# The last feature block's gates moved behind the first attention unit, and the first key product moved inside a transpose turn

### What is the reference?

```python
def reference(x, ...):
    h = layer_norm(x, ln_emb_g, ln_emb_b)
    proj = h @ w_in[i]
    u_s5, x_rg, g_rg, q, k, v, qi, ki, wi = jnp.split(proj, pts, axis=-1)
    y_s5 = s5_mixer(u_s5, ...)
    y_rg = rglru_mixer(x_rg, g_rg, ...)
    y_at = dsa_mixer(q, k, v, qi, ki, wi, positions)
    mix = jnp.concatenate([y_s5, y_rg, y_at], axis=-1) @ w_out[i]
    ...

def rglru_mixer(xr, gate, conv_w, conv_b, wa, ba, wx, bx, lam):
    xc = conv_b
    for k in range(RG_CONV):
        xc = xc + conv_w[k] * xpad[:, k:k + L]
    r = jax.nn.sigmoid(xc_blocks @ wa + ba)
    ig = jax.nn.sigmoid(xc_blocks @ wx + bx)
    log_a = -RG_C * r * jax.nn.softplus(-lam)
    a = jnp.exp(log_a)
    mult = jnp.sqrt(-jnp.expm1(2.0 * log_a))
    _, h = lax.associative_scan(_real_linear_combine, (a, mult * (ig * xc)), axis=1)
    return h * jax.nn.gelu(gate)

def dsa_mixer(q, k, v, qi, ki, wi, positions):
    # indexer scores choose 256 keys for each query; then
    logits = q . k_sel * att_scale
    probs = softmax(where(valid, logits, -inf))
    return probs @ v_sel
```

### What does the change do?

Six edits, in two groups. In the last feature block, the two gate products go to banks 2 and 3 in place of 4 and 5, and are issued by TensorE behind the transposes of unit 0 and the logits of unit 2. ScalarE's tanh and decays of that block follow the copies of unit 1; the roots of blocks 6 and 7 follow the copies of unit 2. GpSimd's last steps and VectorE's gate product of block 7 are reordered to suit. The transposed probabilities of the short units go to `causal` and `short_low`, two mask buffers, in place of `area_c`, so ScalarE's wait for the move of `u` out of `area_c` stands at the first long unit. At the start, the turn of the second x pair is issued in two halves, with the key product of tile 0 between them.

```diff
--- before.py
+++ after.py
@@ -74,6 +74,7 @@
 POWERS_AT = {3: slice(0, 2), 5: slice(2, 3), 7: slice(3, 4)}
 PHASES_AT = {9: (1, 2, 4, 8, 16), 11: (32, 64), 13: (128,)}
 CHOICE = 4
+RG_LAST_GATES, RG_LAST_ROOTS = 0, 2
 S5_AT = 3
 RGS = 3
 
@@ -249,7 +250,6 @@
         late_ring = [(area_b, area_c)[i // 4][:, CH * (i % 4):CH * (i % 4 + 1)] for i in range(LATE)]
         powers = [area_c[:, 2048 * m:2048 * (m + 1)].rearrange("p (i f c) -> p i f c", i=NST, f=PH) for m in (0, 1)]
         u_ph = area_c[:, :].rearrange("p (c f t) -> p c f t", c=2, f=PH)
-        probT = [area_c[:, 2048 * i:2048 * (i + 1)] for i in (0, 1)]
 
         w_kv_t = area_d[:, 0:2560].rearrange("p (k n) -> p k n", k=KT)
         w_qi_t = area_l[:, 0:KT * QI_N].rearrange("p (k n) -> p k n", k=KT)
@@ -300,6 +300,7 @@
         half_pp = scores[:, 0:2048].rearrange("p (r n) -> p r n", r=R)
         p_rows = scores[:, 2048:2560].rearrange("p (r n) -> p r n", r=R)
         score = [scores[:, SCORE_AT[r]:SCORE_AT[r] + WIDTH[r]] for r in range(R)]
+        probT = [[causal[:, :], short_low[:, :]], [area_c[:, 2048 * i:2048 * (i + 1)] for i in (0, 1)]]
         short_keys = score[0].bitcast(i32)
         half_low, half_high = score[0].bitcast(u16)[:, 0::2], score[0].bitcast(i16)[:, 1::2]
 
@@ -313,6 +314,10 @@
 
         bank = [ctx.enter_context(nc.psum_tensor(f"bank{i}", [P, 512], f32)) for i in range(8)]
         tbank = bank[6:8]
+
+        def gate_bank(b, kind):
+
+            return bank[(4 if b < NB - 1 else 2) + kind]
 
 
         x_loaded = [sem(f"x_loaded{i}") for i in range(4)]
@@ -627,14 +632,18 @@
 
             pool.wait_ge(gate_taken, 2)
             gelu_arg(gate_t, gelu_t, gate_arg)
-            for b in range(NB + 2):
+            for b in range(NB):
                 if b >= 2:
                     spread_of(b - 2)
                     inputs_of(b - 2)
-                if 1 <= b <= NB:
+                if b:
                     decay(b - 1)
-                if b < NB:
-                    conv(b)
+                conv(b)
+            spread_of(NB - 2)
+            decay(NB - 1)
+            spread_of(NB - 1)
+            inputs_of(NB - 2)
+            inputs_of(NB - 1)
 
 
             for i in range(NST + 1):
@@ -848,7 +857,7 @@
                     if kind == 0 and b:
                         act.wait_ge(rg_pool, 2 * b)
                     for c in (0, 1):
-                        ins = act.activation(dst[:, c, :], bank[4 + kind][:, c * BLK:(c + 1) * BLK], ACT.Tanh, scale=0.5,
+                        ins = act.activation(dst[:, c, :], gate_bank(b, kind)[:, c * BLK:(c + 1) * BLK], ACT.Tanh, scale=0.5,
                                              bias=rgc[:, 5 + kind, c:c + 1])
                     ins.then_inc(gates_taken, 1)
 
@@ -866,7 +875,7 @@
                 act.activation(twice_t[b % 2], twice_t[b % 2], ACT.Sqrt, scale=0.25).then_inc(rg_root, 1)
 
             act.wait_ge(dve_setup, SETUP_STEPS)
-            for b in range(NB + 1):
+            for b in range(NB):
                 rounds = ROUNDS_AT[b] if b < len(ROUNDS_AT) else (0, 0, 0)
                 if b == 0:
                     for n in range(2):
@@ -875,12 +884,10 @@
                     s5b_taken(2)
                 if b >= 2:
                     root_of(b - 2)
-                if b < NB:
-                    xr_taken(b, 0)
+                xr_taken(b, 0)
                 if b:
                     gates_of(b - 1)
-                if b < NB:
-                    xr_taken(b, 1)
+                xr_taken(b, 1)
                 short_rounds(rounds[0])
                 if b == 0:
                     act.wait_ge(gate_arg, 3)
@@ -888,11 +895,10 @@
                     s5b_taken(3)
                 if b:
                     decays_of(b - 1)
-                if b < NB:
-                    u_taken(b, 0)
-                    short_rounds(rounds[1])
-                    u_taken(b, 1)
-                    short_rounds(rounds[2])
+                u_taken(b, 0)
+                short_rounds(rounds[1])
+                u_taken(b, 1)
+                short_rounds(rounds[2])
             act.wait_ge(feat_taken, 4 * NB)
             act.activation(u_own, u_ph[:, :, PH - 1, :], ACT.Copy).then_inc(u_copied, 1)
             assert rounds_done[0] == 2 * HALF_BITS
@@ -920,18 +926,24 @@
                                bias=neg_max[:, u % 2:u % 2 + 1], accum_out=row_sum[:, r, h:h + 1]).then_inc(exp_done, 1)
 
             exponentials(0)
-            root_of(NB - 1)
-
-            act.wait_ge(u_moved, 16 * 16)
+
             every = slice(0, OWN)
             turned_o = o_turned.rearrange("p (j q) -> p j q", j=4)
             for u, (r, _) in enumerate(UNITS):
                 if u >= 2:
                     act.wait_ge(pv_done, u // 2)
+                if u == HEADS:
+                    act.wait_ge(u_moved, 16 * 16)
                 for i, (a, n) in enumerate(pieces(WIDTH[r])):
                     if i == JOBS_OF[r] // 2 and u + 1 < len(UNITS):
                         exponentials(u + 1)
-                    take(("prob", u, i), probT[u % 2][:, a:a + n], tbank[TURN["prob", u, i] % 2][:, 0:n])
+                    take(("prob", u, i), probT[r][u % 2][:, a:a + n], tbank[TURN["prob", u, i] % 2][:, 0:n])
+                if u == RG_LAST_GATES + 1:
+                    gates_of(NB - 1)
+                    decays_of(NB - 1)
+                if u == RG_LAST_ROOTS:
+                    root_of(NB - 2)
+                    root_of(NB - 1)
                 if u == S5_AT + 9:
                     take(("scale", 0), o_scale, tbank[TURN["scale", 0] % 2][:, :])
                 if u == 10:
@@ -1444,11 +1456,12 @@
             every = slice(0, OWN)
             turned_o = o_turned.rearrange("p (j q) -> p j q", j=4)
             logits(0)
-            join_gate(7)
             logits(1)
             for u in range(len(UNITS)):
                 if u + 2 < len(UNITS):
                     logits(u + 2)
+                if u == RG_LAST_ROOTS:
+                    join_gate(7)
                 if u == S5_AT:
 
                     for b in LAST_SCANS:
@@ -1597,11 +1610,11 @@
                     turn(label + (k,), [x_tile[(first + r) % 4][:, c * P:(c + 1) * P]
                                         for c in (2 * k, 2 * k + 1) for r in (0, 1)])
 
-            def block_turn(b):
+            def block_turn(b, parts=range(4)):
 
                 first = R * (b + 1)
                 pe.wait_ge(normed, first + 2)
-                for k in range(4):
+                for k in parts:
                     if b >= 2:
                         pe.wait_ge(*h_consumed(b - 1, k))
                     elif k >= 2:
@@ -1670,11 +1683,15 @@
                 turn(("key", g), [k_dup[g % 2][:, P * h:P * (h + 1)] for h in range(3)])
 
             for b in range(NB):
-                if b + 1 < NB:
+                if b == 0:
+                    block_turn(1, (0, 1))
+                elif b + 1 < NB:
                     block_turn(b + 1)
                 for k in (2, 3):
                     pe.wait_ge(*h_consumed(b, k))
                 for g in (2 * b, 2 * b + 1):
+                    if g == 1:
+                        block_turn(1, (2, 3))
                     if g >= 2:
                         pe.wait_ge(rope_summed, 2 * R + g - 1)
                         pe.wait_ge(v_taken, g - 1)
@@ -1732,7 +1749,7 @@
                     if b:
                         pe.wait_ge(gates_taken, 2 * (b - 1) + kind + 1)
                     for c in (0, 1):
-                        ins = whole(bank[4 + kind][:, c * BLK:(c + 1) * BLK], w_gates[:, kind, c, :],
+                        ins = whole(gate_bank(b, kind)[:, c * BLK:(c + 1) * BLK], w_gates[:, kind, c, :],
                                     conv_t[b % 2][:, c, :], True, True)
                     ins.then_inc(gates_ready, 1)
 
@@ -1777,13 +1794,13 @@
                 r, h = UNITS[u]
                 j, tiles = h % 4, WIDTH[r] // P
                 if u == 1:
-                    pe.wait_ge(gates_taken, 2 * NB)
+                    pe.wait_ge(gates_taken, 2 * (NB - 1))
                 for i in range(max(0, JOBS_OF[r] - 2), JOBS_OF[r]):
                     pe.wait_ge(*consumed(("prob", u, i)))
                 for t in range(tiles):
                     for v in (0, 1):
                         ins = whole(bank[4 + r][HD * v:HD * (v + 1), j * P:(j + 1) * P], vals[:, t, HD * v:HD * (v + 1)],
-                                    probT[v][:, t * P:(t + 1) * P], t == 0, t == tiles - 1)
+                                    probT[r][v][:, t * P:(t + 1) * P], t == 0, t == tiles - 1)
                 ins.then_inc(pv_done, 1)
 
             def residual(hidden, banks, start):
@@ -1836,8 +1853,6 @@
             for u in (0, 1):
                 for i in range(JOBS_OF[UNITS[u][0]]):
                     logit_piece(u, i)
-                if u == 0:
-                    gates(NB - 1)
 
             for u in range(len(UNITS)):
                 for i in range(len(pieces(WIDTH[R - 1]))):
```

(4 more changed lines are left out.)

### What does the profiler show before the change?

The page is one execution under the profiler, slowest core; times in us unless marked ns, Lnnn a source line. Parts: engine busy times, 40 slices in busy tenths (PEclk is TensorE's granted clock), DMA queues, the critical chain, the costliest instruction groups (busy, mean ns, idle before and its releaser), DMA issues.

```text
span 770.6 us, 9134 instructions; the slowest of 8 cores (750.7 to 770.6 us)
## 1 busy us (share of the span) xinstructions
PE 697.5 (91%) x3236; PEld 553.5 (72%) x3236; DVE 461.1 (60%) x844; ACT 377.8 (49%) x668; POOL 360.3 (47%) x339
## 2 busy tenths in 40 slices
PE   3997998899989999998768798799899999999995
PEld 2755765676868888886647566588777888888884
DVE  5875688878999759999659786533512011111114
ACT  3131422325766797786474145744644343444342
POOL 3111111100014586778922343243457788788883
PEclk9887888778878888889879899999999999999998
DMA  8934465153001111110312000057645456656611
GB/s 252 327 114 109 124 164 150 56 163 110 0 1 55 55 55 55 55 56 0 75 35 83 1 2 1 14 165 221 219 138 187 161 179 184 193 185 189 193 56 55
DMA packets 22781, 85.46 MB, mean 111 GB/s; under 512 B 2640, under 2 KB 5072, under 8 KB 20048
## 3 DMA queue, kind: packets, MB, share of 16 engines
q1 hardware_dynamic: 22736, 84.88, 35.8%
HBM read 73.33 MB, written 9.44 MB: 107 GB/s over the span
## 4 chain that ended last, share of the span: by engine, by line
PE 70%; DVE 14%; POOL 6%; ACT 5%; issue 3%; DMA 1%; DVEq 0%; POOLq 0%; SPq 0%; ACTq 0%
PE bank L1625 33%; PE bank L1616 10%; PE bank L1618 9%; PE bank L1617 9%; PE bank L1591 5%; PE bank L1765 2%; POOL area_d L563 2%; DVE scores L1258 1%; DVE stats L1023 1%; PE bank L1712 1%; ACT area_b L919 1%; POOL rstd L512 1%; POOL area_l_parts L672 1%; DMA area_b<-in_x_own 1%; DVE area_d L1397 1%
## 5 line engine op out<-in xcount | busy, mean ns | idle before, releaser
L1625 PE MATMUL bank<-area_a,area_b 128*128 128x256 f32 x512 | 132.8, 428 | 0.0
L1625 PEld LDWEIGHTS bank<-area_a,area_b 128*128 128x128 f32 x512 | 111.4, 218 | 19.1
L672 POOL TENSOR_TENSOR area_l_parts<-area_b,area_l_parts 128x1024 fp32r<-128x1024 f32 x36 | 86.3, 2423 | 22.5 <-ACT area_l_parts L910 22.5
L672 POOL TENSOR_TENSOR area_l_parts<-area_c,area_l_parts 128x1024 fp32r<-128x1024 f32 x34 | 80.7, 2401 | 28.0 <-ACT area_l_parts L910 28.0
L1625 PE MATMUL bank<-area_d,area_a 128*128 128x320 f32 x256 | 89.7, 516 | 0.0
L1616 PE MATMUL bank<-area_l_parts,keys_parts 128*128 128x512 f32 x208 | 82.9, 398 | 1.8 <-POOL area_l_parts L672 1.4
L1617 PE MATMUL bank<-area_l_parts,keys_parts 128*128 128x512 f32 x208 | 81.7, 393 | 0.0
L1618 PE MATMUL bank<-area_l_parts,keys_parts 128*128 128x512 f32 x208 | 81.6, 393 | 0.0
L1625 PEld LDWEIGHTS bank<-area_d,area_a 128*128 128x128 f32 x256 | 57.7, 231 | 25.1 <-issue 2.8
L1284 DVE TENSOR_SCALAR_CACHE_REDUCE hits_long<-scores,cand_i 128x2048 f16<-128x2048 f32 x31 | 72.7, 2346 | 1.0
L1530 DVE SCALAR_TENSOR_TENSOR area_d<-area_d,bank 128x256 f32<-128x256 f32 x22 | 9.3, 422 | 101.1 <-ACT area_d L997 101.0
(11 more groups left out here) (316 smaller groups left out, 1478.0 us busy)
## 6 DMA issues: line engine op xcount, KB each, us to landing
area_b<-in_ffn_w_up SPq DMA_DIRECT2D x22, 512.0 KB, 4.1
area_c<-in_ffn_w_up SPq DMA_DIRECT2D x22, 512.0 KB, 4.2
area_b<-in_x_seq SPq DMA_DIRECT2D x16, 512.0 KB, 8.6
h_spill<-area_a SPq DMA_DIRECT2D x8, 1024.0 KB, 6.4
area_a<-h_spill SPq DMA_DIRECT2D x8, 1024.0 KB, 6.0
area_b<-in_ffn_w_down SPq DMA_DIRECT2D x12, 512.0 KB, 3.7
area_c<-in_ffn_w_down SPq DMA_DIRECT2D x10, 512.0 KB, 3.7
ring<-in_w_out SPq DMA_DIRECT2D x8, 512.0 KB, 4.8
```

The source lines that it names most:

```text
L672: pool.tensor_tensor(low, ring_of(m)[0], high.bitcast(f32), ALU.subtract).then_inc(split_low, 1)
L1625: return pe.matmul(dst, left, right, start=start, stop=stop)
```

### How fast was the old version?

| | |
|---|---|
| time, median of 2 runs | 771.85 us (770.46 to 773.23) |
| the profiled execution | 772.38 us |
| its span, slowest core (core 3) | 770.6 us; the cores from 750.7 to 770.6 us |
| PE busy | 697.5 us, 91% of the span |
| DVE busy | 461.1 us, 60% |
| ACT busy | 377.8 us, 49% |
| POOL busy | 360.3 us, 47% |

### What was predicted before the run?

The prediction took gaps on TensorE, at the start and where attention begins, as what the change could shorten: 771.85 - 4.5 (start) - 7 (attention) = 760.4, called 761 us, range 754.5 to 767.5 us.

### Faster or slower?

New time over old: 0.9898, so faster.

The changed kernel takes 762.78 us (median of 43 runs) against 772.20 us of the kernel before (median of 42 runs). The ratio is 0.9898, with a 95% interval from 0.9861 to 0.9934: faster by about 1%. The medians are over all runs and the ratio is over the fast runs alone, so that it stands for some 8 us and the medians for 9.4 us. The times of a kernel lie in groups: of the 42 runs before, 3 took 760 to 764 us and 26 took 769 to 775 us, and of the 43 runs of the changed kernel 29 took 755 to 764 us. The profiled execution has a span of 761.6 us on its slowest core, core 3 again.

The account below looks back on a forecast made before the run.

Parts of the forecast that it names:

- second term: Where attention begins: unit 0 can begin about 10.7 us earlier with the last gates moved behind it; 7 us remain.
- The start term: Second x pair's turn: tile 0's key product in TensorE's gap moves its chain up about 5 us, 4.5 us counted.
- The kept gain: From the start to attention: the chain passes on without another engine's fixed time, so the 4.5 us are kept.
- The attention term: Start of attention: last block's gates hold unit 0 back about 10.7 us; moving them gains 7 us at the scans.
- The cost that the prediction named but mispriced: Units 1 and 2: gates, decays and roots now lie there and the scans wait, so 7 of 10.7 us remain.

### Why the time came out near the prediction, though its second term did not hold

The cause of the gain that the runs show is the start: the key product of tile 0 placed in the idle time of TensorE within the second x pair's turn. With this alone, on one chip, the kernel took 766.77 us against 774.18 us before (ratio 0.9908, 0.9882 to 0.9934). The moved gates, decays and roots of the last block alone gave 775.27 us (ratio 1.0015, 0.9997 to 1.0034), which is no gain, and both together 769.53 us (ratio 0.9935, 0.9910 to 0.9960), 2.8 us more than the start alone. Over the many runs the whole change took the median from 772.20 to 762.78 us, a ratio of 0.9898 (0.9861 to 0.9934). That is 9.4 us in the medians where the one chip shows 4.6 us, and no run shows where the rest comes from.

The total. The prediction said 761 us, 754.5 to 767.5, most likely within 2%. That holds, but in part by luck. It was a sum of 4.5 us from the start and 7 us from attention. On the one chip the start gave 7.4 us, and attention between no change and a loss of 2.6 us by its interval beside the kernel before, and a loss of 2.8 us beside the start alone. A term that was too small and one that was too large made up for each other.

The start term. The prediction read two waits of TensorE, 3.24 and 1.90 us, put one tile's product of about 6 us in them, and took off a little for VectorE. The mechanism was right: of the waits 1.32 us stayed, and a new one of 1.72 us came at the next key turn. The term was sized too small, at 4.5 us for 7.4 us. What it left out is the clock behind a gap. On a core where the gap stayed, the granted clock was 0.62 from 62 to 66 us, between the two levels of 1.2 and 2.4 GHz, and two tiles took 10.20 us; where it was filled the clock was 1.00 and they took 8.94 us, and the second ended 6.3 us earlier in all. So 1.3 us of the 6.3 us are the two tiles' own shorter time, and the rest is that they began earlier. Over 60 to 100 us the clock on that core was 0.87 with the gap and 1.00 without. What makes up the rest of the 7.4 us is not shown.

The kept gain. The prediction held that the shift would pass on to attention. It did: between the kernel with the moved gates alone and the one with the changed start alone (core 0), the first instruction of the indexer moved from 174.5 to 168.0 us and the first masked maximum of attention from 371.6 to 365.7 us, 5.9 us earlier. In the traces of the whole change and of the kernel before, on the cores whose granted clock was at 0.94 or more from 230 to 345 us (six and four of eight), the first masked maximum is at 365.0 and 370.7 us in the mean, 5.7 us earlier. Their end is only 2.9 us earlier (748.7 and 751.7 us), as 3.4 us are lost between the maximum and the scans.

The attention term, the step that failed. The prediction held that the last gates held unit 0 back by 10.7 us and that 7 us of this would remain. It read the wait on the slowest core, where TensorE stood at a granted clock of 0.81 and was busy without a break from 230 to 345 us, and its feature products ended at 376 us. There the gates at 381.18 us did stand ahead of unit 0, whose maximum was ready at 379.21 us and whose exponential began at 389.97 us. But on a core of the same trace at full clock the feature products had ended at 349 us. Its lines for the gates, the first masked maximum, the maximum of unit 0 and the exponential are:

```profile
359.81 3.55 PE L1625 MATMUL bank<-area_d,w_gates 128*128 128x256 f32 x8 [10.02 <-POOL area_d L592]
...
368.97 0.69 DVE L1408 CUSTOM_DVE_ANT_0 area_b<-bank,scores 128x512 f32<-128x512 f32 x1
...
370.32 0.16 DVE L1415 TENSOR_REDUCE neg_max<-part_max 128x1 f32<-128x2 f32 x1
...
371.65 1.13 ACT L919 ACTIVATE area_b<-area_b,neg_max 128x1024 f32<-128x1024 f32 x1
```

VectorE, which first settles the chosen keys, came last. The gates began 9 us before its first masked maximum, and the exponential followed the maximum (370.48 us) by 1.2 us, while ScalarE finished the decays. So an earlier issue of unit 0 could win 1.2 us there and not 10.7 us. The kernel's time is that of its slowest core, so the core read was a fair one, but it stood for one clock only, and the profile's other cores showed this before the change was made. On the chip of the experiments, where no profile has a core at 0.81 in this stage, the moved gates alone gave no gain (774.18 to 775.27 us).

The cost that the prediction named but mispriced. It said that the gates, decays and roots would now lie among units 1 and 2 and that the scans wait for them, and charged 10.7 - 7 = 3.7 us of a gain of 10.7 us. On cores near full clock nearly all of this gain was absent and the charge stayed: the scans of blocks 6 and 7 began 22.8 us behind the first masked maximum where it had been 19.4 us. That distance grew by 3.4 us. The chain runs from ScalarE's gates to GpSimd's decay step and back; this step, a multiply-add of 128x512 in two instructions, took 1.49 us in its old place and 3.78 us in the new one, and ScalarE waited 3.2 us for it with the next exponentials behind, so that TensorE idled for 4.05 us ahead of unit 3. With this step computed by ScalarE itself TensorE's idle fell to 1.9 us on all eight cores and the distance to 19.4 to 19.7 us on four of them and 20.7 to 21.8 us on the others. So the hand-over is all of the loss on at least half of the cores and from a third to two thirds of it on the rest, where the remainder wasn't taken apart. The time fell from 769.53 to 767.14 us; the intervals of the two ratios overlap (0.9910 to 0.9960 and 0.9877 to 0.9932), so the waits show this more surely than the times.

Why the GpSimd step is slow there. It runs from 376.29 to 380.06 us, while VectorE has two passes over 128x2048, one with two inputs from SBUF:

```profile
375.78 2.34 DVE L1375 SCALAR_TENSOR_TENSOR scores<-scores,key_i,hits_long 128x2048 f32<-128x2048 f32 x1
378.16 1.48 DVE L1376 TENSOR_SCALAR scores<-scores 128x2048 f32<-128x2048 f32 x1
...
376.29 3.77 POOL L609 TENSOR_SCALAR area_d<-area_d,cst 128x256 f32<-128x256 f32 x2 [14.84 <-ACT area_d L860]
...
339.29 2.35 DVE L1364 TENSOR_SCALAR_CACHE_REDUCE hits_long<-scores,key_i 128x2048 f16<-128x2048 f32 x1
...
340.39 1.09 POOL L609 TENSOR_SCALAR area_d<-area_d,cst 128x256 f32<-128x256 f32 x2 [1.28 <-ACT area_d L860]
```

These are timelines of VectorE and GpSimd on a core of the changed kernel at nearly full clock. The last two lines are the block before: the same two GpSimd instructions took 1.09 us there, beside a pass of VectorE with one input of 128x2048. So it is not enough that VectorE is busy. The Trainium skill (SBUF — State Buffer, "SBUF: two separate sides") says that VectorE and GpSimd lock a shared port pair for a whole instruction when VectorE reads two SBUF inputs or is in a fast two-port mode. The overlap and the durations agree with that; no run moved VectorE's passes away, so this cause is argued, not shown.

What stays open. The whole change gave 0.9898 over many runs and 0.9935 on the chip of the experiments, with intervals that overlap little. The profile before has four cores at 0.81 up to the attention, the one after has none. On the slowest core 7.3 of the 9.0 us between the two profiles lie between the first masked maximum and the scans (30.1 to 22.8 us). That is the size of the predicted attention term, but a core at full clock has 19.4 us there without the change, so the lower clock and the late gates can't be told apart. Nor do the other runs show a gain on cores of low clock: in runs of the changed kernel, 18 cores with a mean granted clock of 0.887 to 0.892 ended at 770.5 to 777.6 us, and the three cores at 0.889 to 0.891 in the profile before at 767.9 to 770.6 us, though a mean does not say where the low stretch lay. No run compared the two kernels on cores of that clock at the same place, so neither this nor what decides which cores stay at 0.81 is settled.

### What carries over to other kernels?

Read a wait on every group of cores that the clock table tells apart, not on the slowest core alone: a wait that one clock makes last may be absent at the other, and the work that was moved to remove it still costs. Filling idle time of TensorE can be worth more than its own length, as the clock behind it was slower: two waits of 5.1 us filled in part gave 7.4 us here (5.1 to 9.1 us by the interval). Before a short GpSimd step is moved into a chain between two engines, look at what VectorE does at that moment, and price the step by what it takes there (3.78 us here, 1.09 us one block earlier).

### What did the runs show of the hardware that was not expected?

In one execution of the kernel before, cores 2 and 3 had a granted clock of 0.77 to 0.82 from 20 to 345 us, beside cores 0 and 1 of the same die at 0.97 to 1.00 from 230 to 345 us; each pair went together. In the changed kernel's execution cores 4 and 5 had 0.81 from 20 to about 120 us and 1.00 from 230 us, so the lower clock can end within the run.

A gap of 5 us in TensorE's work (3.42 and 1.54 us of idle, core 0) was followed by a clock of 0.62 over the next 4 us, where the same stretch without most of the gap had 1.00; over all eight cores it was 0.50 to 0.63 against 1.00.
